# Gate as row dots on VectorE, maxima spread by one product, the last projection tile by tile, heads a step later

## The chip, the cores and the metric

The kernel runs on all 8 cores of one Trainium2 chip. The cores do not talk to each other; each works on its own share of the tokens. The time is that of the device, in microseconds, of the slowest core. Before the change it is 843.11 us, the median of 3 runs (842.21 to 843.41).

## The reference

One mixer layer of a hybrid backbone on 128 context tokens and 2048 latent tokens, with D = 1024:

```python
h = rmsnorm(x, norm_g) * (1 + scale) + shift          # shift, scale, gate = split(silu(c) @ w_ada + b_ada, 3)
q, k, v, o, z_a, g_if, u, v_b, z_b, g_a, g_b = split_cols(h @ w_in)
h_a = mlstm_bidir(q, k, v, g_if + b_if, C0, n0, m0)   # 4 heads of 256, both directions, chunks of 128
y_a = sigmoid(o) * h_a * silu(z_a)
y_b = u * spatial_gate(v_b, g_sgu, w_s, b_s) * silu(z_b)
merged = sigmoid(g_a) * (y_a @ w_proj_a) + sigmoid(g_b) * (y_b @ w_proj_b)
y = rmsnorm(x + gate * (merged @ w_out), norm_f)
```

The modulation (`shift`, `scale`, `gate`) has two versions: one from `c_ctx` for context tokens, one from `c` for latent tokens. In the mLSTM the exponents are stabilised by a running maximum per token, head and direction; the final context states are outputs too. All is float32.

## The kernel before

Each core owns two latent chunks (256 tokens) and 16 context tokens, 272 columns in all (`TOK`). Activations lie feature-major: 128 partitions x 8 feature tiles (`KT`) x tokens. A float32 product is made of three fast passes: each operand is split into a rounded high part and a low rest. For weights this is done on the fly: ScalarE rounds a unit of 128 x 1024 into `whi` (`split`, L659), VectorE subtracts into `wlo` (`split`, L1219), and TensorE multiplies (L882, L898, L921).

The program is a list of steps (`STEPS`), each a projection block of two or four weight units. SyncE's queue streams the units into a ring; a slot is loaded again when TensorE has used its unit (`w_used`). Order: `q`, `o`/`z`, `u`/`zb`, `ga`, `gb` (steps 0 to 27; results go to DRAM as `own_d`), then 28 `kv` steps in which each core builds the states of all foreign chunks, and from step 56 on (`LATE`) the late part: `vb` 0 to 3, `kT` 0 to 3, `v` 0 to 3, `pb` 0 and 1, `gate` 0, `pb` 2, `gate` 1, `pb` 3, `pa` 0 to 3, `out` 0 to 3.

All engines walk the same list. In step i TensorE makes the block of step i and then its hooks (`HOOKS[i]`): side products such as `mix` (spatial gate), `scores`, `heads` and `turn` of each head, `cscores`, `cden`, `cheads`, `ckeys`, `cstate` for the context. VectorE and ScalarE in their step i first evacuate the block of step i-1, then serve the hooks of step i-1, and then split the weights of step i+1 (`ahead`). So whatever stands before the splits in VectorE's step delays them. TensorE's side results use four banks; `take(b)` waits until the last use of bank b has been read.

Parts that the change touches:

- Gate: two steps of kind `gate` (L861 to L870) multiply the silu of `c` (parts in `few_c`) with the last third of `w_ada`, 16 products of 512 columns each; VectorE copies rows (L1303), and the hook `gate` turns them with 8 transposes (L1082) into `modT`.
- Maxima: at step LATE+2 VectorE makes `CM`, 4 rows (one per head) x 2 directions x 256, with scans (`own_maxima`, L1450 on). In `scores` of head h, TensorE spreads row h over 128 partitions: float32 products of `sel` with `CM`, one per direction (L1011). In the trace these are four records per head.
- Hooks: `mix` 0 to 3 stand behind `kT` 2, `mix` 4 to 7 behind `kT` 3, `scores` 0 behind `v` 0, and then a head each two steps; `scores` 3 behind `gate` 0, `heads` 3 behind `pb` 2, `turn` 3 behind `gate` 1.
- GpSimd's queue (the software queue, L590 on): after the last state is stored it issues the small tables `sel`, `wsT`, `wsC`, `trim`, then, each after a certain step, `bsr`, `uz` (own_d[2]), `qT` (own_d[0]), `Sh`, `gateA`, `mg_sum`, `ga_ring`. The semaphore `small` counts the first five.
- Tail: after `out` 3 (step 81) VectorE forms `yT` (L1344), ScalarE squares (L726), TensorE sums with ones (L1187), VectorE and GpSimd make the root, TensorE spreads it (L1191), VectorE scales by root and `norm_f` (L1728), and SyncE stores.

## Time and profile before

| | us |
|---|---|
| median of 3 runs | 843.11 |
| profiled execution, its own time | 843.68 |
| span of its slowest core (core 2) | 842.1 |
| spans of the 8 cores | 838.4 to 842.1 |
| TensorE busy | 811.6 |
| VectorE busy | 407.6 |
| ScalarE busy | 276.2 |
| GpSimd busy | 76.2 |

The profile is of one execution. The span runs from the first to the last instruction of a core; the program's own time is a little longer. Names: PE is TensorE, PEld its weight loads, DVE VectorE, ACT ScalarE, POOL GpSimd, SP SyncE; a q behind a name is that engine's sequencer. L921 is line 921 of the kernel. Operands stand as out<-in. Two tensors that share a place are shown by one name: `uz`, `yT` and `yblo` share one, `mg_sum` is shown as `mglo_raw`, `gateA` as `yahi_raw`, `haT` as `yalo_raw`, `hn` is its own. A matmul's duration holds its latency; how far apart products start tells what one costs. The "idle" of an engine is the time just before an instruction, with what ended it behind an arrow.

### The profile page before, as it was taken

The page shows a single profiled execution, that of the slowest core. Times are in us where ns is not written, and L with a number is a line of the kernel's source. Part 1 is how long each engine was busy: PE and PEld are TensorE (multiplying, and loading weights), DVE is VectorE, ACT ScalarE, POOL GpSimd, SP SyncE. Part 2 cuts the span into 40 slices and gives each one's busy share as a digit, 9 for nine tenths or more (in the row PEclk, how much of TensorE's full clock was granted, in tenths as well). Part 3 has the DMA queues.
Part 4 walks back from the last instruction along what each step waited for, and adds up shares of the span by engine and source line. Part 5 has one row for each costly group of instructions (what it writes and reads, how often), then busy time and mean ns, then how long its engine had stood idle before and what let it go on. Part 6 is the DMA issues. An engine that isn't in the chain of part 4 may idle for free.

```text
span 842.1 us, 13180 instructions; the slowest of 8 cores (838.4 to 842.1 us)
## 1 busy us (share of the span) xinstructions
PE 811.6 (96%) x5054; PEld 732.8 (87%) x5054; DVE 407.6 (48%) x686; ACT 276.2 (33%) x403; POOL 76.2 (9%) x77
## 2 busy tenths in 40 slices
PE   3799999999999999999999999999999999999995
PEld 1499999999998888888888888888999999988994
DVE  2566979967342215312422232322533557577763
ACT  1256777675331103111310130111334332235240
POOL 1024533300000000000000000000100000000011
PEclk9789999999999999999999999999999999999997
DMA  8999867646660003100310030002395542356641
GB/s 252 330 272 281 245 220 221 190 141 191 168 187 1 1 0 101 51 1 1 101 51 0 1 100 26 1 0 73 114 310 171 182 128 82 123 172 225 201 131 53
DMA packets 30445, 107.32 MB, mean 127 GB/s; under 512 B 3612, under 2 KB 3868, under 8 KB 29616
## 3 DMA queue, kind: packets, MB, share of 16 engines
q1 hardware_dynamic: 26784, 90.44, 34.8%
q0 software_dynamic: 3312, 14.78, 5.2%
q10 hardware_dynamic: 288, 1.26, 0.7%
q8 instruction: 41, 0.67, 0.3%
...
## 4 chain that ended last, share of the span: by engine, by line
PE 89%; DMA 4%; DVE 3%; SPq 2%; issue 1%; ACT 1%; POOLq 0%; DVEq 0%; ACTq 0%; POOL 0%
PE blk L882 37%; PE blk L921 29%; PE blk L898 8%; PE side L997 5%; DMA mod_b<-w_mod 2%; PE side L970 2%; SPq L479 1%; PE side L1037 1%; PE blk L854 1%; PE side L1035 1%; DMA hrem_raw<-x_rem 1%; PE side L1016 1%; DMA wlo_raw<-w_units 1%; PE side L1057 1%; ACT whi L659 1%
## 5 line engine op out<-in xcount | busy, mean ns | idle before, releaser
L882 PE MATMUL blk<-whi,hrem 128*128 128x512 f32 x896 | 283.1, 392 | 0.0
L882 PEld LDWEIGHTS blk<-whi,hrem 128*128 128x128 f32 x896 | 168.3, 188 | 36.2
L1219 DVE TENSOR_TENSOR wlo<-wlo_raw,whi 128x1024 fp32r<-128x1024 f32 x119 | 151.6, 1295 | 86.3 <-ACT whi L659 84.4
L882 PE MATMUL blk<-wlo,hrem 128*128 128x512 f32 x448 | 174.9, 390 | 0.0
L921 PE MATMUL blk<-hown,whi 128*128 128x272 f32 (+1 forms) x848 | 170.0, 296 | 0.0
L659 ACT ACTIVATE whi<-wlo_raw 128x1024 fp32r<-128x1024 f32 x119 | 122.1, 1051 | 79.4 <-DMA wlo_raw<-w_units 79.4
L921 PEld LDWEIGHTS blk<-hown,whi 128*128 128x128 f32 x848 | 136.5, 188 | 0.2
L1315 DVE SCALAR_TENSOR_TENSOR kslot<-blk,ew,kslot 128x256 fp32r<-128x256 f32 x56 | 27.0, 483 | 216.0 <-ACT vslot L710 216.0
L921 PE MATMUL blk<-hown,wlo 128*128 128x272 f32 (+1 forms) x424 | 127.6, 301 | 0.6 <-DVE stage L1310 0.6
L708 ACT ACTIVATE kslot<-blk,ew 128x256 fp32r<-128x256 f32 x56 | 26.6, 475 | 257.2 <-PE blk L882 242.0
L882 PEld LDWEIGHTS blk<-wlo,hrem 128*128 128x128 f32 x448 | 84.2, 188 | 17.1
L921 PEld LDWEIGHTS blk<-hown,wlo 128*128 128x128 f32 x424 | 79.8, 188 | 1.0 <-issue 0.7
L898 PE MATMUL blk<-whi,hown 128*128 128x256 f32 x384 | 69.9, 282 | 0.0
L898 PEld LDWEIGHTS blk<-whi,hown 128*128 128x128 f32 x384 | 59.4, 188 | 0.1
L898 PE MATMUL blk<-wlo,hown 128*128 128x256 f32 x192 | 54.0, 281 | 0.0
L997 PEld LDWEIGHTS side<-vslot,kslot 128*128 128x128 f32 x336 | 44.1, 190 | 2.3
L997 PE MATMUL side<-vslot,kslot 128*128 128x258 f32 x336 | 44.7, 282 | 0.0
L544 POOL TENSOR_TENSOR hrem_raw<-hrem_raw 128x1024 f32<-128x1024 f32 (+2 forms) x21 | 39.3, 1872 | 15.9 <-ACT hrem_raw L664 13.5
L898 PEld LDWEIGHTS blk<-wlo,hown 128*128 128x128 f32 x192 | 36.1, 188 | 0.0
...
L921 PE MATMUL blk<-hown,whi_end 128*128 128x272 f32 x144 | 27.6, 289 | 0.0
L699 ACT ACTIVATE stage<-blk 128x544 f32<-128x544 f32 x20 | 12.4, 622 | 40.0 <-PE blk L921 40.0
...
## 6 DMA issues: line engine op xcount, KB each, us to landing
...
```

The costliest lines, as they stand in the source:

```text
L479: sp.dma_start(w_mod_at(m), w_mod[m]).then_inc(m_loaded[m], 16)
L544: op = nc.gpsimd.tensor_tensor(lower, lower, upper, ALU.add)
L659: nc.scalar.activation(w_part(0, n), w_raw(n), ACT.Copy).then_inc(w_hi, 1)
L699: nc.scalar.activation(stage[n % 3], b[:, :, 0:TOK], ACT.Sigmoid).then_inc(stage_act if s.kind in BY_ACT else z_sig, 1)
L708: nc.scalar.activation(kslot[m % SLOTS][0], b[:, c, 0:DH], ACT.Copy, scale=ew[:, 2 * s.g + c, s.j:s.j + 1])
L882: last = nc.tensor.matmul(b[:, c, :], hrem[l][:, 2 * s.g + c, K, :], w_part(r, n)[:, k * 512:(k + 1) * 512], start=(K == 0 and q == 0), st ...
L898: last = nc.tensor.matmul(out, hown[l][:, K, lo:lo + P], w_part(r, n)[:, k * DH:(k + 1) * DH], start=(K == 0 and q == 0), stop=(K == KT - ...
L921: last = nc.tensor.matmul(b[:, f, 0:hi - lo], w_part(l, n)[:, k * DH + f * P:k * DH + (f + 1) * P], src[r][:, K, lo:hi], start=(K == 0 and ...
L970: last = nc.tensor.matmul(side[1][:, 0:w], few[:, at:at + P], src, start=(K == 0 and r == 1), stop=(K == KT - 1 and r == 0))
L997: last = nc.tensor.matmul(side01[:, a, 0:DV], kslot[m % SLOTS][l][:, a * P:(a + 1) * P], vslot[m % SLOTS][r], start=(c == 0 and q == 0), s ...
L1219: nc.vector.tensor_tensor(w_part(1, n), w_raw(n), w_part(0, n).bitcast(F32), ALU.subtract).then_inc(w_split, 1)
L1315: nc.vector.scalar_tensor_tensor(out=kslot[m % SLOTS][1], in0=b[:, c, 0:DH], scalar=ew[:, 2 * s.g + c, s.j:s.j + 1], in1=kslot[m % SLOTS][ ...
```

## The change

1. The two `gate` steps go, with their rows, transposes and 8 weight units of the SyncE stream. The third part of `w_ada` is laid out as 8 tiles of 128 output features x 1024 inputs (`w_gate`). GpSimd's queue loads them into four buffers in the places of `yT`/`uz` and `mg_sum`. The silu of `c` is stored to DRAM at the start and loaded in the late part into every partition (`csil_rows`, 8 KB each, in the place of `haT`). VectorE makes two dots per tile (one per version) with a summing operation, one tile in step LATE+2, two each in LATE+3, +4 and +5, one in LATE+6 (`GATE_DOTS`), after the splits of the step. `uz` and `mg_sum` are loaded only when their places are free.
2. The maxima are split into a rounded part (rows 0 to 3) and a rest (rows 32 to 35) in `CMs`, the other rows being zero; `sel` has ones at h and 32 + h and is rounded on VectorE in step LATE+2, after a wait for the five small tables. One product of 512 columns replaces the two float32 products per head.
3. Order: `kT` j and `v` j alternate. `mix` 0 to 3 and `scores` 0 stand behind `kT` 1 (step 62), `mix` 4 to 7 and `heads` 0 behind `v` 1, then a head each two steps; the turn of head 3 stands behind `pb` 2 with a whole step between it and `heads` 3. The input of `pa` is split in one part of 8 tiles instead of three parts.
4. The last `out` step makes its first feature tile completely and then its second; VectorE and ScalarE take them one by one. ScalarE weights `yT` by `norm_f` while the root is made, and VectorE scales two tiles at a time.
5. `load_x` of later units waits for the squares of earlier ones, with fewer semaphores; the modulation's units are waited for in pairs.

The core of the diff (inside `build`, indentation cut by eight):

```diff
--- before.py
+++ after.py
@@ -59,11 +60,10 @@
...
     order += [(k, j) for k in ("ga", "gb") for j in range(4)] + [("kv", h) for h in range(H)]
-    order += [(k, j) for k in ("vb", "kT", "v") for j in range(4)]
-    order += [("pb", 0), ("pb", 1), ("gate", 0), ("pb", 2), ("gate", 1), ("pb", 3)]
-    order += [(k, j) for k in ("pa", "out") for j in range(4)]
+    order += [("vb", j) for j in range(4)] + [(k, j) for j in range(4) for k in ("kT", "v")]
+    order += [(k, j) for k in ("pb", "pa", "out") for j in range(4)]
     for kind, j in order:
-        n = 4 if kind in ("gate", "kv") else 2
+        n = 4 if kind == "kv" else 2
         units = list(range(unit, unit + n))
         unit += n
         for g in range(REM // 2 if kind == "kv" else 1):
@@ -105,17 +105,21 @@
...
 HOOKS = {i: [] for i in range(len(STEPS) + 1)}
-_v = FIRST["v"]
 for _at, _name, _arg in [
-        (-2, "mix", 0), (-2, "mix", 1), (-2, "mix", 2), (-2, "mix", 3), (-1, "mix", 4), (-1, "mix", 5), (-1, "mix", 6), (-1, "mix", 7),
-        (0, "scores", 0), (0, "cscores", 0), (1, "heads", 0), (2, "scores", 1), (2, "turn", 0), (2, "cden", 0), (3, "heads", 1),
-        (4, "scores", 2), (4, "turn", 1), (4, "cheads", 0), (5, "heads", 2), (6, "scores", 3), (6, "turn", 2), (7, "heads", 3),
-        (8, "turn", 3), (8, "ckeys", 0), (9, "cstate", 0), (10, "gate", 0)]:
-    HOOKS[_v + _at].append((_name, _arg))
+        (6, "mix", 0), (6, "mix", 1), (6, "mix", 2), (6, "mix", 3), (6, "scores", 0),
+        (7, "mix", 4), (7, "mix", 5), (7, "mix", 6), (7, "mix", 7), (7, "heads", 0), (8, "turn", 0), (8, "scores", 1), (9, "heads", 1),
+        (10, "turn", 1), (10, "scores", 2), (11, "heads", 2), (11, "cscores", 0), (12, "turn", 2), (12, "scores", 3),
+        (13, "cden", 0), (13, "heads", 3), (14, "cheads", 0), (14, "turn", 3), (15, "ckeys", 0), (16, "cstate", 0)]:
+    HOOKS[LATE + _at].append((_name, _arg))
 Y_TILES = ((0, P), (P, 2 * P), (2 * P, TOK))
 Y_BANKS = (2, 0, 1)
-YA_AFTER = (("cheads", 0), ("turn", 2), ("turn", 3))
-YA_TILES = ((0, 4), (4, 6), (6, 8))
+YA_AFTER = (("turn", 3),)
+YA_TILES = ((0, 8),)
+GATE_DOTS = {2: [0], 3: [1, 2], 4: [3, 4], 5: [5, 6], 6: [7]}
+GATE_BUFS = 4
@@ -476,10 +487,12 @@
...
             for m in range(PER_PAIR * j, PER_PAIR * (j + 1)):
-                sp.dma_start(w_mod_at(m), w_mod[m]).then_inc(m_loaded[m], 16)
+                sp.dma_start(w_mod_at(m), w_mod[m]).then_inc(m_loaded[m // 2 if m < MOD_LATE else m - MOD_LATE // 2], 16)
...
         def load_x(u, k):
-            sp.dma_start(h_raw(1, u)[:, k, :, :], x_rem[2 * (u - 2) + k]).then_inc(x_loaded[u], 16)
+            if u >= 4 and k == 0:
+                sp.wait_ge(sq_done, u - 2)
+            sp.dma_start(h_raw(1, u)[:, k, :, :], x_rem[2 * (u - 2) + k]).then_inc(x_loaded[2 + u % 2], 16)
@@ -588,28 +603,45 @@
...
             pool.wait_ge(spilled[s], 16 * spills_before(s, len(FIRST_PART)))
+        def gate_load(k):
+            if k >= GATE_BUFS:
+                pool.wait_ge(gate_dots, k - GATE_BUFS + 1)
+            pool.dma_start(gate_w[k % GATE_BUFS], w_gate[k]).then_inc(gate_loaded[k % GATE_BUFS], 16)
         def after(step):
...
             pool.wait_ge(w_used, STEPS[LATE + step].units[-1] + 1)
+        pool.wait_ge(csil_stored, 16)
+        pool.dma_start(csil_rows, csil_d.rearrange("p k j -> (p k) j").unsqueeze(0).broadcast_to([P, D, 2])).then_inc(csil_loaded, 16)
         small = late_loaded["small"]
-        for place, source in ((sel[:, :, :], select), (wsT[:, :, :], ws_t), (wsC[:, :, :], ws_ctx), (trim[:, :, :], tri)):
+        for place, source in ((sel_raw[:, :, :], select), (wsT[:, :, :], ws_t), (wsC[:, :, :], ws_ctx), (trim[:, :, :], tri)):
             pool.dma_start(place, source).then_inc(small, 16)
+        gate_load(0)
+        gate_load(1)
         after(0)
         pool.dma_start(bsr[:, :, :], b_s).then_inc(small, 16)
+        gate_load(2)
         after(1)
-        pool.dma_start(uz[:, :, :], own_d[2]).then_inc(late_loaded["u"], 16)
+        gate_load(3)
+        pool.dma_start(qT[:, :, :], own_d[0]).then_inc(late_loaded["q"], 16)
         after(2)
-        pool.dma_start(qT[:, :, :], own_d[0]).then_inc(late_loaded["q"], 16)
+        pool.dma_start(Sh[0][:, :, :, :], state_d[0]).then_inc(sh_loaded[0], 16)
+        gate_load(4)
         after(3)
-        pool.dma_start(Sh[0][:, :, :, :], state_d[0]).then_inc(sh_loaded[0], 16)
+        gate_load(5)
+        gate_load(6)
+        pool.dma_start(Sh[1][:, :, :, :], state_d[1]).then_inc(sh_loaded[1], 16)
+        gate_load(7)
         pool.wait_ge(vms_done, 1)
         nc.gpsimd.tensor_tensor(vss[:, 1, :], vss[:, 1, :], neghalf[:, 0:1].broadcast_to([P, OWNC + 1]),
                                 ALU.pow).then_inc(vpow_done, 1)
+        pool.wait_ge(gate_dots, 6)
+        pool.dma_start(uz[:, :, :], own_d[2]).then_inc(late_loaded["u"], 16)
         after(5)
-        pool.dma_start(Sh[1][:, :, :, :], state_d[1]).then_inc(sh_loaded[1], 16)
-        after(6)
         pool.dma_start(gateA[:, :, :], own_d[1]).then_inc(late_loaded["o"], 16)
         after(7)
+        pool.wait_ge(gate_dots, KT)
         pool.dma_start(mg_sum[:, :, :], own_d[4]).then_inc(late_loaded["gb"], 16)
         after(8)
         for s in range(2):
@@ -720,10 +752,15 @@
...
             elif s.kind == "out":
-                act.wait_ge(y_made, s.j + 1)
                 if s.j >= 2:
                     act.wait_ge(ysum, s.j - 1)
-                nc.scalar.activation(zs[s.j % 2][:, :, :], yT[:, 2 * s.j:2 * s.j + 2, :], ACT.Square).then_inc(ysq_made, 1)
+                if s.j < 3:
+                    act.wait_ge(y_made, s.j + 1)
+                    nc.scalar.activation(zs[s.j % 2][:, :, :], yT[:, 2 * s.j:2 * s.j + 2, :], ACT.Square).then_inc(ysq_made, 1)
+                else:
+                    for f in range(2):
+                        act.wait_ge(y_made, s.j + f + 1)
+                        nc.scalar.activation(zs[1][:, f, :], yT[:, 2 * s.j + f, :], ACT.Square).then_inc(ysq_made, 1)
@@ -810,6 +845,11 @@
...
         evacuate(STEPS[-1])
+        act.wait_ge(ysq_made, 5)
+        for ft in range(KT):
+            last = nc.scalar.activation(yT[:, ft, :], yT[:, ft, :], ACT.Copy, scale=norm_f[:, ft:ft + 1])
+            if ft % 2:
+                last.then_inc(y_weighted, 1)
@@ -855,21 +895,23 @@
...
+        def last_products(s):
+            for f in range(2):
+                for uu, n in enumerate(s.units):
+                    pe.wait_ge(w_split, n + 1)
+                    for k in range(4):
+                        K = 4 * uu + k
+                        for q, (l, r) in enumerate(PASSES):
+                            last = nc.tensor.matmul(blk[s.p][:, f, 0:TOK], w_part(l, n)[:, k * DH + f * P:k * DH + (f + 1) * P],
+                                                    (mghi, mglo)[r][:, K, :], start=(K == 0 and q == 0), stop=(K == KT - 1 and q == 2))
+                last.then_inc(y_half, 1)
         def block_products(s, between):
             b = blk[s.p]
             if s.i >= 2:
                 pe.wait_ge(*block_read(STEPS[s.i - 2]))
-            if s.kind == "gate":
...
-            elif s.kind == "kv":
+            if s.kind == "kv":
                 if s.j == 0:
                     pe.wait_ge(h_ready, 1 + 2 * s.g + 2)
                 for uu, n in enumerate(s.units):
@@ -1006,10 +1051,9 @@
...
                     pe.wait_ge(late_loaded["q"], 16)
-                    pe.wait_ge(kT_made, 4)
-                for d in range(2):
-                    last = nc.tensor.matmul(out[:, d * OWN:(d + 1) * OWN], sel[:, h, :], CM[:, d, :], start=True, stop=True)
-                full(last, 2)
+                pe.wait_ge(kT_made, h + 1)
+                pe.wait_ge(cm_parts, 1)
+                full(nc.tensor.matmul(out[:, 0:2 * OWN], sel[:, h, :], CMs[:, :, :].rearrange("p d t -> p (d t)"), start=True, stop=True), 2)
                 out = take(0)
                 for c in range(OWNC):
                     for a in range(HT):
@@ -1181,8 +1220,8 @@
...
         for n, part in enumerate((yacc[:, 0, :], zs[1][:, 0, :], zs[1][:, 1, :])):
-            if n == 1:
-                pe.wait_ge(ysq_made, 4)
+            if n:
+                pe.wait_ge(ysq_made, 3 + n)
             for t, (lo, hi) in enumerate(Y_TILES):
                 last = nc.tensor.matmul(sums[t][0:hi - lo, 0:1], part[:, lo:hi], ones[:, 0:1], start=(n == 0), stop=(n == 2))
         last.then_inc(ycol, 1)
@@ -1335,16 +1371,22 @@
...
-                block_done(dve, s)
+                if s.j < 3:
+                    block_done(dve, s)
                 if s.j == 0:
                     dve.wait_ge(late_loaded["xown"], 16)
                 for f in range(2):
                     ft = 2 * s.j + f
+                    if s.j == 3:
+                        dve.wait_ge(y_half, f + 1)
                     for lo, hi, j in ((0, CTXO, 0), (CTXO, TOK, 1)):
                         last = nc.vector.scalar_tensor_tensor(out=yT[:, ft, lo:hi], in0=b[:, f, lo:hi],
                                                               scalar=modT[:, 2 * KT + ft, j:j + 1], in1=xown[:, ft, lo:hi],
                                                               op0=ALU.mult, op1=ALU.add)
-                last.then_inc(y_made, 1)
+                    if s.j == 3:
+                        last.then_inc(y_made, 1)
+                if s.j < 3:
+                    last.then_inc(y_made, 1)
@@ -1460,6 +1502,11 @@
...
+            then(nc.vector.memset(CMs_raw[:, :, :], 0.0))
+            then(nc.vector.tensor_copy(CMs[:, :, :], CMs_raw[:, :, :]))
+            dve.wait_ge(side_read[3], 1)
+            then(nc.vector.tensor_copy(CMs[0:H, :, :], CM))
+            nc.vector.tensor_tensor(CMs[32:SROWS, :, :], CM, CMs[0:H, :, :].bitcast(F32), ALU.subtract)
             for d in range(2):
                 nc.vector.tensor_tensor(cB[:, d * H:(d + 1) * H, :], LF[:, d, 0, :].unsqueeze(2).broadcast_to([P, H, CTXO]),
                                         cupto[:, d, :].unsqueeze(1).broadcast_to([P, H, CTXO]), ALU.mult)
@@ -1615,6 +1656,23 @@
...
+        def gate_dot(k):
+            dve.wait_ge(csil_loaded, 16)
+            dve.wait_ge(gate_loaded[k % GATE_BUFS], 16 * (k // GATE_BUFS + 1))
+            col = 2 * KT + k
+            if k:
+                dve.wait_ge(gate_dots, k)
+            for j in range(2):
+                last = nc.vector.scalar_tensor_tensor(out=gate_w[k % GATE_BUFS] if j else products, in0=gate_w[k % GATE_BUFS], scalar=1.0, in1=csil_rows[:, :, j],
+                                                      op0=ALU.mult, op1=ALU.mult, accum_out=modT[:, col, j:j + 1])
+            last.then_inc(gate_dots, 1)
+            if k == KT - 1:
+                dve.wait_ge(gate_dots, KT)
+                nc.vector.tensor_tensor(modT[:, 2 * KT:, :], modT[:, 2 * KT:, :], b_ada[:, 2 * KT:].unsqueeze(2).broadcast_to([P, KT, 2]),
+                                        ALU.add).then_inc(gate_dots, 1)
+                dve.wait_ge(gate_dots, KT + 1)
         def low_ya(n):
             lo, hi = YA_TILES[n]
             dve.sem_inc(ya32, 1)
@@ -1681,10 +1738,20 @@
...
                 own_maxima()
+                dve.wait_ge(late_loaded["small"], 16 * 5)
+                nc.vector.tensor_copy(sel[:, :, :], sel_raw[:, :, :]).then_inc(cm_parts, 1)
             if i == LATE + 3:
                 own_stabilisers()
             if i == LATE + 4:
                 context_stabilisers()
+            if i == LATE + 6:
+                dve.wait_ge(vpow_done, 1)
+                dve.wait_ge(late_loaded["small"], 16 * 5)
+                nc.vector.tensor_scalar(wss[:, :, 0:CTXO], wsC[:, :, :], vss[:, 1, OWNC:OWNC + 1], None, ALU.mult)
+                for c in range(OWNC):
+                    last = nc.vector.tensor_scalar(wss[:, :, CTXO + c * P:CTXO + (c + 1) * P], wsT[:, :, :], vss[:, 1, c:c + 1], None, ALU.mult)
+                last.then_inc(ws_scaled, 1)
             if i and STEPS[i - 1].kind == "pa":
                 merged_low(STEPS[i - 1])
             for name, arg in HOOKS.get(i - 1, []):
@@ -1696,23 +1763,17 @@
...
                         diagonal(u)
+            for k in GATE_DOTS.get(i - LATE, []):
+                gate_dot(k)
             for u in SCALED_AT[i]:
                 scale(u)
             if i == FIRST["kv"]:
                 chain_slots()
             for c in LOW_AT[i]:
                 low(c)
-            if i == FIRST["kT"] + 1:
+            if i == LATE + 5:
                 dve.wait_ge(vss_done, OWNC + 1)
                 nc.vector.tensor_scalar(vss[:, 1, :], vss[:, 0, :], 1.0 / D, EPS, ALU.mult, ALU.add).then_inc(vms_done, 1)
-            if i == FIRST["kT"] + 2:
...
@@ -1724,9 +1785,10 @@
...
         dve.wait_ge(ybcast, 1)
-        for ft in range(KT):
-            nc.vector.scalar_tensor_tensor(out=yT[:, ft, :], in0=yT[:, ft, :], scalar=norm_f[:, ft:ft + 1], in1=side[Y_BANKS[0]][:, P:P + TOK],
-                                           op0=ALU.mult, op1=ALU.mult).then_inc(y_scaled, 1)
+        for n in range(KT // 2):
+            two = yT[:, 2 * n:2 * n + 2, :]
+            dve.wait_ge(y_weighted, n + 1)
+            nc.vector.tensor_tensor(two, two, side[Y_BANKS[0]][:, P:P + TOK].unsqueeze(1).broadcast_to([P, 2, TOK]), ALU.mult).then_inc(y_scaled, 1)
 return nc
```

## Rows read from the trace of the kernel before

**Rows 1.** The page's first part: busy time, share, instructions.

```profile
PE 811.6 (96%) x5054; PEld 732.8 (87%) x5054; DVE 407.6 (48%) x686; ACT 276.2 (33%) x403; POOL 76.2 (9%) x77
```

**Rows 2.** Waits of TensorE from 610 us: total, times, longest.

```profile
PE side L1046 <- DVEq L1547: 0.7, 1, 0.7
PE side L1035 <- DVEq L1532: 0.6, 1, 0.6
```

**Rows 3.** Timeline of TensorE: start, duration; first gate product and what follows the last.

```profile
743.95 0.58 PE L869 MATMUL blk<-wlo,few 128*128 128x512 f32 x1
...
747.93 1.12 PE L1011 MATMUL side<-CM,sel 4*128 4x256 f32 x4
```

**Rows 4.** The chain that ended last: start, duration, what.

```profile
42.45 8.14 PE blk L854 x42
...
618.19 8.52 PE blk L898 x72
627.15 25.32 PE blk L921 x144
652.60 0.54 PE side L1057 x4
653.27 0.54 PE side L1057 x4
...
674.80 1.06 PE side L1011 x4
...
784.53 0.58 PE side L1082 x8
```

**Rows 5.** Timeline of GpSimd: issues of the first and the fifth small table.

```profile
606.55 0.51 POOL L596 DMA_DIRECT2D sel<-select  x1 [3.82 <-DMA state_d<-run_state]
...
608.68 0.54 POOL L598 DMA_DIRECT2D bsr<-b_s  x1
```

**Rows 6.** DMA issues from 590 to 830 us: size, median us to landing.

```profile
uz<-own_d POOLq DMA_DIRECT2D x1, 1088.0 KB, 14.7
yahi_raw<-own_d POOLq DMA_DIRECT2D x1, 1088.0 KB, 6.4
bsr<-b_s POOLq DMA_DIRECT2D x1, 544.0 KB, 11.6
```

**Rows 7.** Stretch 616 to 626 us: busy PE, PEld, DVE, ACT, POOL; clock, DMA share, GB/s.

```profile
616.00:626.00 10.00, 10.00 (x87) 9.85 (x86) 2.30 (x7) 1.93 (x3) 0.53 (x1) 1.00 1.00 332
```

**Rows 8.** Timeline of VectorE from 590 to 662 us.

```profile
611.10 1.23 DVE L1219 TENSOR_TENSOR wlo<-wlo_raw,whi 128x1024 fp32r<-128x1024 f32 x1 [2.95 <-ACT whi L659]
...
618.04 0.24 DVE L1475 TENSOR_TENSOR em<-side,MS 128x8 f32<-128x8 f32 x2 [2.09 <-PE side L1169]
...
645.97 2.36 DVE L1219 TENSOR_TENSOR wlo<-wlo_raw,whi 128x1024 fp32r<-128x1024 f32 x2 [5.89 <-ACT whi L659]
...
653.31 0.50 DVE L1562 SCALAR_TENSOR_TENSOR yacc<-side,cst,bsr 128x272 f32<-128x272 f32 x1 [4.02 <-PE side L1057]
653.92 0.44 DVE L1565 TENSOR_TENSOR uz<-uz,yacc 128x272 f32<-128x272 f32 x1
```

**Rows 9.** VectorE's groups by line and shape: busy, mean ns, idle before.

```profile
L1372 DVE SCALAR_TENSOR_TENSOR run_state<-side,cst,run_state 128x514 f32<-128x514 f32 x28 | 20.9, 746 | 5.4 <-PE side L997 4.7 <-DVE run_state L1358 0.7
...
L1390 DVE SCALAR_TENSOR_TENSOR LF<-GS,AB 128x68 f32<-128x68 f32 x2 | 0.4, 226 | 2.2 <-ACT AB L784 2.2
```

**Rows 10.** Stretch 48 to 50 us, columns as in rows 7.

```profile
48.00:50.00 2.00, 2.00 (x16) 2.00 (x16) 0.40 (x1) 0.00 (x0) 1.86 (x2) 0.87 1.09 358
```

**Rows 11.** Timeline of VectorE in the tail.

```profile
827.79 1.16 DVE L1344 SCALAR_TENSOR_TENSOR yT<-blk,modT,qT 128x16 f32<-128x16 f32 x4 [4.90 <-PE blk L921]
...
836.34 3.36 DVE L1728 SCALAR_TENSOR_TENSOR yT<-yT,cst,side 128x272 f32<-128x272 f32 x8 [1.98 <-PE side L1191]
```

**Rows 12.** Timeline of TensorE in the tail: the sums of squares.

```profile
829.90 1.97 PE L1187 MATMUL side<-cst,zs 128*128 128x1 f32 x12 [1.74 <-ACT zs L726]
```

**Rows 13.** Timeline of VectorE near 741 us: a two-input operation out of PSUM.

```profile
741.22 0.71 DVE L1327 TENSOR_TENSOR mglo_raw<-mglo_raw,blk 128x544 f32<-128x544 f32 x1
```

100 lines of the change are left out of this document (40 added, 60 removed).

## The prediction

> **What bounds the kernel now.** Read the page's busy shares first: TensorE is busy 96% of the span [rows 1]. Idle time of another engine therefore costs nothing, and a change pays only if it takes work or a wait off TensorE, or shortens the two ends of the program. Read next who waited for whom on TensorE in the last part: between 610 us and the tail there are only two waits of size, 0.7 us before the turning of head 3 and 0.6 us before the heads' products [rows 2]. So everything that VectorE, ScalarE, GpSimd and the queues do from 610 to 827 us is hidden, and what matters of the change is whether it stays hidden. The chain of waits gives the length of each step there: 8.5 us for a `vb` or `v` step, 25.32 / 3 = 8.44 us for a `kT` step, 8.96 us from the start of step 59 (the last `vb`) to the next one, with its side products [rows 4]. Last, the DMA windows: from 616 to 626 us all queues together are at share 1.00 and 332 GB/s [rows 7]. That stretch is the one into which the change puts its new transfers.
>
> **What is taken off TensorE.** (a) The two gate steps. One goes from 743.95 to 747.93, 3.98 us for 16 products [rows 3]; two are 7.96 us. Their turning is 0.58 us [rows 4]. (b) The two waits of 0.7 and 0.6 us: after the change a whole `pb` step (48 products) stands between the heads and the turn of head 3, where a gate step of 3.98 us stood, and the scores of head 3 are no longer behind weights that are used up in 3.98 us for four units. I count both as gone, 1.3 us; if they stay, that is the loss. (c) The maxima: four products of 1.06 us per head in all [rows 4] become one of 512 columns in one pass. The gate products have 512 columns and come each 3.98 / 16 = 0.25 us, so 4 x 0.81 = 3.3 us. (d) The tail. VectorE's last four results take 1.16 us [rows 11] and two of them now lie under the second half's products: -0.55. ScalarE squares half as much afterwards: -0.3. TensorE then adds 6 products instead of 12 of its 1.97 us [rows 12]: -1.0. The last scaling is 3.36 us in eight operations [rows 11]; a two-input operation with 544 elements out of PSUM takes 0.71 [rows 13], and four come 0.64 apart: 2.6, so -0.8. Weighting by norm_f on ScalarE has from 829 to 836 us for some 3 us of work and costs nothing. Together -2.6. Sum of the gains: 7.96 + 0.58 + 1.3 + 3.3 + 2.6 = 15.8 us.
>
> At the front, the silu in two steps and the waits on pairs of modulation units lie in a stretch that waits for transfers, and `load_x`'s new wait is for squares made three steps earlier: nothing. The CM parts (memset, two copies, one subtraction) fall in VectorE's idle time from 608 to 611 us: nothing.
>
> **What is added: a wait ahead of the splits of step 59.** In step 58 VectorE now waits for all five small transfers, because it rounds `sel`, and only then splits the weights of step 59. Behind that wait in VectorE's queue stand exactly these two splits, and TensorE waits for the first of them. In the profile VectorE made them from 611.10 on, and TensorE needed the first at 618.19 [rows 4, 8]. The last of the five transfers, `bsr`, was issued at 608.68 and took 11.6 us: it landed at 620.3 [rows 5, 6]. So even with no new traffic this wait ends 2.1 us after TensorE's need. The change puts ahead of `bsr`, in the same queue, the silu rows spread over 128 partitions (128 x 8 KB = 1.05 MB) and two gate rows of weights (0.52 MB each): 2.1 MB. Bounds: the total over all queues stays 332 GB/s, and the weights' own total is the same, so at least 2.1 / 0.332 = 6.3 us, landing at 626.6; if the software queue gets only half the rate, 12.6 us, landing at 632.9. I take 629, a little nearer the lower end, because once TensorE stands still no more weights are asked for. Add the copy of `sel` (0.6) and one split (1.2; two take 2.36 in rows 8): TensorE starts step 59 at 630.9 instead of 618.19. Stall 12.7 us, bounds 10.3 and 16.5.
>
> The Trainium skill, "DMA: Bandwidth & Descriptors", section "Queues, rings and completion order", says that each DMA engine takes turns between the queues that have work. By that rule the landing would be at the upper end as long as weights are queued; no row here separates the queues.
>
> **The clock after that stall.** At the start, products of the projection kind began at 42.45 us and the granted clock was still at its lower level of 1.2 GHz until about 48.5: the stretch 48 to 50 us has 0.87 [rows 4, 10]. Such a restart costs half of 6 us, 3 us; not less than 0, and 2.6 is what I take. Step 59 then ends at 630.9 + 8.96 + 2.6 = 642.5; steps 60, 61, 62 (`kT`, `v`, `kT`: 8.44, 8.5, 8.44) end at 667.9, and four mixes, 0.67 apart [rows 4], at 670.6.
>
> **VectorE's queue from there.** Price of a dot: an operation of this form takes 226 ns for 68 elements and 746 for 514 [rows 9], slope 1.17 ns, so 1.34 us for 1024; two of them and the writing of two sums: 2.8 us, bounds 2.5 (1.23 as a split) and 5. Second split done 632.0; dot 0 634.8; own stabilisers, six short operations of which the first two take 0.24 [rows 8], 1.4 in all: 636.2; splits 638.6; dots 1, 2 644.2; context stabilisers 0.7, splits 2.4, dots 3, 4: 652.9; splits, dots 5, 6: 660.9. TensorE needs the splits at 642.5, 650.9 and 659.4 and gets them in time. Then the mean square, the power on GpSimd and `v`'s copy: 662.2. Only now is `uz` loaded, as its place held gate weights. In the profile such a load took 6.4 to 14.7 us [rows 6]; I take 8, landing at 670.2. Mix 0 starts there (VectorE is free at 668.5, after dot 7), each mix takes 1.15 us, and the third frees its bank at 670.2 + 2.3 + 0.5 = 673.0 [rows 8]. The scores of head 0 now stand directly behind the mixes and take that bank: they start at 673.1, not 670.6. That is a wait of 2.5 us, bounds 1 and 9. Without the change's waits they would have started at 618.19 + 8.96 + 8.44 + 8.5 + 8.44 + 2.7 = 655.2, so all three costs together are 17.9 us (12.7 + 2.6 + 2.5, rounded).
>
> From there on, VectorE has per step at most about 8.5 us of work against 8.9 to 16 on TensorE, and the weights' queue is lighter by 4 MB: I cost it at nothing; if a step is late, it is some 0.5 us at the first `pa` step, where one ya part of eight tiles replaces three.
>
> **Sum.** 17.9 - 15.8 = +2.1 us. The profiled execution took 843.7 us for a span of 842.1; it would be 845.8 with a span of 844.2. The median of the runs is 843.1, 0.6 below, so I forecast 845.1 us.
>
> **Rivals.** (A) The small transfers land sooner. Mechanism: the added 2.1 MB run beside `bsr`, not ahead of it, and the stall is short. For it: `bsr` and the twice as large `uz`, issued one after the other, landed at 620.3 and 624.3, so transfers overlap. Against it: share 1.00 in that stretch. It decides from a landing before 627; at 623 the stall is 6.7 us, the later waits shift with it, and the time is about 839. This is the case on the faster side. Its limit is a landing at 620.3: some 836.
> (B) A dot costs twice as much. The sum with a pair at 5.0 us: splits for steps 61 and 62 come 2 and 4 us late, the scaled weights 5 us late, mix 0 at 686 us: +16, about 861. Against it is that 68 elements of two SBUF inputs took 226 ns, which is the full rate; but no operation of the profile also sums. The Trainium skill, "Vector Engine (DVE) Microarchitecture Reference", section "Points that are easy to get wrong", says that this form with two SBUF sources that are not bf16 halves its throughput; the trace disagrees for the form without a sum.
> (C) `uz` late, or gate weights late inside VectorE's queue. With 14.7 us for `uz` the wait is 9 us: 852. For it: `gateA` follows it in the queue at once. Against: outside the full stretch such loads took 6.4.
>
> **Chances and range.** Forecast (its own range 840 to 850) 0.50, A 0.20, B 0.15, C 0.15. The forecast's 2.0 us are hardly more than what a measurement tells from no change, 0.2% or 1.7 us; of its 0.50, 0.08 is faster, 0.17 the same, 0.25 slower. A gives 0.18 faster and 0.02 same, B 0.15 slower, C 0.13 slower and 0.02 same: faster 0.26, same 0.21, slower 0.53. Range 837 to 859: A and C lie in it, most of B outside.
>
> **What would show it.** In TensorE's waits of the changed kernel: one of 10 to 17 us at the projection line near 618 us, released by VectorE's split; on VectorE an idle time before the copy of `sel`, ended by a transfer; the granted clock below 1 behind it; the first scores' product waiting some 2 us for the third mix; no waits before head 3 and its turn; the page's projection products without the gate line, TensorE busy some 11 us less. The forecast is wrong if the stall is under 8 us (then A), or if the dots' line shows a mean above 2 us (then B).

## The result, and the profile after

| | before | after |
|---|---|---|
| median of the runs, us | 842.66 (841.87 to 843.41) | 861.12 (856.32 to 892.55) |
| ratio to before, 95% interval | | 1.021 (1.018 to 1.024) |
| profiled execution: its time, span of its slowest core | 843.7, 842.1 | 858.0, 856.3 |
| TensorE busy | 811.6 | 806.1 |
| software queue, q0 | 14.78 MB | 20.10 MB |

The change makes the kernel about 2% slower, where 845.1 us was forecast, 2.0 us more than before, and 837 to 859 was the range. In some executions, here the one of 892.55 us, some of the cores have a lower granted clock and the time is some per cent longer; the ratios, and the times of the experiments below, leave these out, and the other three of the changed kernel took 856.3, 858.0 and 864.2 us.

The first view is the list of TensorE's waits in the whole changed kernel (what waited, what released it: total, times, longest). It answers to [rows 2].

```profile
...
PE blk L940 <- DVE wlo L1258: 12.4, 1, 12.4
PE side L1056 <- DVE yacc L1609: 7.0, 1, 7.0
PE side L1108 <- DVE hn L1590: 3.4, 1, 3.4
PE side L1230 <- DVE yacc L1785: 2.6, 1, 2.6
...
PE blk L966 <- DVE wlo L1258: 0.7, 1, 0.7
```

In the profile of before the late part had waits of 0.7 and 0.6 us. Both are gone (no line for the heads' products or the turn), and there are three new ones: 12.4 us at step 59 for VectorE's split, 7.0 us at the first spread of maxima (L1056) for the third mix, and 3.4 us at the context's scores (L1108) for the end of head 2. The 2.6 of L1230 is in the tail and was there before.

The second view is the chain that ended last (start, duration, what); it answers to [rows 4].

```profile
610.02 16.79 DMA bsr<-b_s
627.25 1.22 DVE wlo L1258
628.60 10.79 PE blk L940 x72
...
644.11 10.27 DMA wlo_raw<-w_units
...
662.70 8.67 DMA uz<-own_d
...
674.89 0.76 PE side L1056
675.65 3.71 PE side L1060 x8
679.36 9.27 PE blk L940 x72
...
752.37 3.34 PE side L1108 x16
755.71 7.87 PE blk L966 x48
...
838.23 6.07 PE blk L906 x48
```

Read it downward. Between 610 and 744 us the chain leaves TensorE for a transfer three times, where the chain of before was all TensorE's from 600 to 744 us. The last small table is issued at 610.02 and lands 16.79 us later; the split stands behind it; then TensorE makes the 72 products of step 59 in 10.79 us, not 8.52 [rows 4]. The same slowing follows the other waits: 8 score products take 3.71 us, where they took 1.92 in the profile of before, the context's 16 take 3.34 (1.69 before), and the 48 of the next `pb` step 7.87 (6.05 in its later steps). The windows show the clock behind it. Columns: busy us of TensorE, its weight loads, VectorE, ScalarE, GpSimd; granted clock, DMA share, GB/s.

```profile
620.00:630.00 10.00, 1.40 (x6) 1.43 (x7) 3.10 (x4) 1.06 (x1) 0.00 (x0) 0.50 0.98 334
630.00:640.00 10.00, 10.00 (x74) 10.00 (x73) 9.58 (x19) 0.72 (x3) 0.53 (x1) 0.84 0.59 184
...
670.00:680.00 10.00, 5.11 (x13) 3.99 (x14) 7.40 (x18) 3.15 (x7) 0.00 (x0) 0.54 0.44 151
680.00:690.00 10.00, 10.00 (x85) 10.00 (x83) 4.31 (x8) 1.15 (x2) 0.53 (x1) 0.95 0.14 33
750.00:760.00 10.00, 7.63 (x37) 7.66 (x38) 5.08 (x14) 2.21 (x3) 0.00 (x0) 0.66 0.01 2
```

In each stretch with a wait the granted clock is at its lower level (0.50, 1.2 GHz) for a while. In the first the DMA share is 0.98 although TensorE makes almost no products: the transfers themselves are what is waited for. On VectorE the same place looks like this (idle time before an instruction and its releaser in brackets); it answers to [rows 8, 9].

```profile
626.90 0.42 DVE L1742 CAST sel<-sel_raw 36x512 fp32r<-36x512 f32 x1 [16.62 <-DMA bsr<-b_s]
...
629.52 1.21 DVE L1667 SCALAR_TENSOR_TENSOR kT<-yT,yalo_raw 128x1024 f32<-128x1024 f32 x1
630.66 0.08 DVE L1667 DVE_READ_ACCUMULATOR kT<-yT,yalo_raw 128x1 f32 x1
...
671.47 0.50 DVE L1609 SCALAR_TENSOR_TENSOR yacc<-side,cst,bsr 128x272 f32<-128x272 f32 x1 [2.56 <-DMA uz<-own_d]
```

VectorE idles 16.62 us in front of the small copy of `sel`. The dots themselves are short: 1.21 us, and the read of the sum starts 1.14 us after the dot does. At the first mix VectorE waits 2.56 us for `uz`: that is only part of the 7.0 us for which TensorE waits there. VectorE was free for the mix at 668.9, and TensorE had come to the scores at 667.9.

**The sum over the trace.** The chain has the first `vb` step at these places, in after and then in before:

```profile
588.17 8.52 PE blk L940 x72
```

```profile
590.16 8.52 PE blk L898 x72
```

The profiled core of after was 1.99 us ahead there, so step 59 was due at 618.19 - 1.99 = 616.2, and the first scores at 616.2 + 37.0 (the steps as in the prediction) = 653.2. They started at 674.89: 21.7 us lost, as 12.4 (wait), 2.3 (10.79 against 8.52) and 7.0 (wait). The half clock behind them adds 3.71 - 1.92 and 9.27 - 8.53, 2.5 us. The context's scores add 3.4 + 1.65 + 1.8 = 6.9 us. Losses 31.1. Gains: gate steps and turning 8.5, two waits 1.3, maxima 2.5 and tail 2.4 (both measured below), together 14.7. 842.1 - 2.0 + 31.1 - 14.7 = 856.5, against a span of 856.3.

### The profile page after: what moved, and what is told of

Its sections match the earlier page's. It is cut to its first block, busy times and chain, and to the rows that moved or that the text cites. A ratio compares the mean times of both kernels' runs of the same rounds, so it can differ in the third digit from the quotient of the medians.

```text
span 856.3 us, 13106 instructions; the slowest of 8 cores (847.1 to 856.3 us)
## 1 busy us (share of the span) xinstructions
PE 806.1 (94%) x5002; PEld 729.7 (85%) x5002; DVE 417.5 (49%) x706; ACT 272.6 (32%) x401; POOL 82.0 (10%) x87
## 3 DMA queue, kind: packets, MB, share of 16 engines
q0 software_dynamic: 4656, 20.10, 7.1%
## 4 chain that ended last, share of the span: by engine, by line
PE 84%; DMA 7%; DVE 2%; SPq 2%; issue 2%; ACT 1%; POOL 0%; DVEq 0%; POOLq 0%; ACTq 0%
PE blk L924 36%; PE blk L966 28%; PE blk L940 5%; PE side L1042 5%; DMA mod_b<-w_mod 2%; DMA bsr<-b_s 2%; PE side L1015 2%; SPq L490 2%; PE side L1081 2%; DMA wlo_raw<-w_units 2%; PE side L1079 1%; PE side L1060 1%; PE blk L894 1%; DMA uz<-own_d 1%; PE blk L906 1%
## 5 line engine op out<-in xcount | busy, mean ns | idle before, releaser
L1258 DVE TENSOR_TENSOR wlo<-wlo_raw,whi 128x1024 fp32r<-128x1024 f32 x111 | 141.9, 1301 | 63.9 <-ACT whi L691 61.0
L966 PE MATMUL blk<-hown,whi 128*128 128x272 f32 (+1 forms) x848 | 169.9, 296 | 0.0
L966 PEld LDWEIGHTS blk<-hown,whi 128*128 128x128 f32 x848 | 136.5, 188 | 0.3
L691 ACT ACTIVATE whi<-wlo_raw 128x1024 fp32r<-128x1024 f32 x111 | 114.6, 1052 | 66.6 <-DMA wlo_raw<-w_units 66.5
L966 PE MATMUL blk<-hown,wlo 128*128 128x272 f32 (+1 forms) x424 | 127.8, 302 | 0.5 <-DVE stage L1346 0.5
L940 PE MATMUL blk<-whi,hown 128*128 128x256 f32 x384 | 72.9, 290 | 12.4 <-DVE wlo L1258 12.4
L966 PEld LDWEIGHTS blk<-hown,wlo 128*128 128x128 f32 x424 | 79.8, 188 | 1.0 <-issue 0.6
L940 PEld LDWEIGHTS blk<-whi,hown 128*128 128x128 f32 x384 | 61.8, 196 | 12.7 <-issue 12.6
L557 POOL TENSOR_TENSOR hrem_raw<-hrem_raw 128x1024 f32<-128x1024 f32 (+2 forms) x21 | 38.9, 1854 | 13.7 <-ACT hrem_raw L696 11.4
L966 PE MATMUL blk<-hown,whi_end 128*128 128x272 f32 x144 | 27.5, 289 | 0.0
L731 ACT ACTIVATE stage<-blk 128x544 f32<-128x544 f32 x20 | 12.4, 618 | 37.1 <-PE blk L966 36.9
```

The lines of the kernel that those rows point to most:

```text
L557: op = nc.gpsimd.tensor_tensor(lower, lower, upper, ALU.add)
L691: nc.scalar.activation(w_part(0, n), w_raw(n), ACT.Copy).then_inc(w_hi, 1)
L940: last = nc.tensor.matmul(out, hown[l][:, K, lo:lo + P], w_part(r, n)[:, k * DH:(k + 1) * DH], start=(K == 0 and q == 0), stop=(K == KT - ...
L966: last = nc.tensor.matmul(b[:, f, 0:hi - lo], w_part(l, n)[:, k * DH + f * P:k * DH + (f + 1) * P], src[r][:, K, lo:hi], start=(K == 0 and ...
L1258: nc.vector.tensor_tensor(w_part(1, n), w_raw(n), w_part(0, n).bitcast(F32), ALU.subtract).then_inc(w_split, 1)
```

## The experiments

Theory: three waits make the loss, each with an own cause in the order of the work (the small tables ahead of the splits; the mixes behind late dots and weights; the context's scores behind head 2), and what the change takes off TensorE is real. Rivals: the work of the dots on VectorE is too much; or the added transfers take their time wherever the waits stand.

### The copy of `sel` behind the scaled weights, a_sel_late

```diff
             own_maxima()
-            dve.wait_ge(late_loaded["small"], 16 * 5)
-            nc.vector.tensor_copy(sel[:, :, :], sel_raw[:, :, :]).then_inc(cm_parts, 1)
...
             last.then_inc(ws_scaled, 1)          # i == LATE + 6
+            nc.vector.tensor_copy(sel[:, :, :], sel_raw[:, :, :]).then_inc(cm_parts, 1)
```

> The changed kernel, but sel is rounded on VectorE in step LATE+6, behind the wait for the small tables that stands there already, not in step LATE+2 ahead of the splits. Theory (the wait ahead of the splits costs 12.4 us, and the lower clock behind it 2.3 us more): the wait of TensorE at the vb line near 616 us is gone, no other as long takes its place, and the time falls from 858 by 12 to 15 us, to 843 to 846. Rival 1 (VectorE is overloaded by the dots, and the wait for bsr only hid it): waits of TensorE for splits appear in the next steps, and the time stays above 853. Rival 2 (the weights for step 59 would have been late anyway in the full DMA stretch): the wait stays above 5 us, released by a transfer of weights.

Measured: 849.0 and 849.1 us (the changed kernel 856.3, 858.0, 864.2); with two runs no ratio is given. The wait of step 59 is gone: on no core is a wait in front of a `vb` or `v` step longer than 1.6 us. But not all of its 12 us came back. The list of TensorE's waits:

```profile
PE blk L966 <- DVE wlo L1258: 5.6, 3, 4.5
PE side L1056 <- DVE yacc L1609: 3.4, 1, 3.4
PE side L1108 <- DVE hn L1590: 3.2, 1, 3.2
```

New waits of 5.6 us for splits (L966) stand behind it. VectorE now waits for gate tiles (`DMA yT<-w_gate`, 9.9 us in two waits), and the splits stand behind those dots. The cause of the first wait is confirmed, its price was partly a loan: 7 to 9 us came back against the two shorter runs of the changed kernel, not 12 to 15. Rival 1 named these waits for splits; on three cores they are 4.8 to 5.6 us in all, but the time is below its 853.

### Context scores ahead of head 2, b_cscores_first

```diff
-        (10, "turn", 1), (10, "scores", 2), (11, "heads", 2), (11, "cscores", 0), (12, "turn", 2), ...
+        (10, "turn", 1), (10, "scores", 2), (11, "cscores", 0), (11, "heads", 2), (12, "turn", 2), ...
```

> The changed kernel, but in the hooks of step LATE+11 cscores 0 stands ahead of heads 2, not behind it. Theory (cscores takes bank 3, which heads 2 has just filled, so TensorE waits for VectorE's whole division: 3.4 us, and the lower clock behind it costs 1.7 us in cscores and 1.8 us in the pb step): the wait at the cscores line is gone and the time falls by 5 to 7 us, from 858 to 851 to 853. Rival (heads 2 would wait for VectorE in its place, since its banks are read by the context's part): a wait of 2 us or more at the heads' line, and less than 2 us gained.

Measured: 851.98 us (851.75 to 853.42), ratio 1.0097 (1.0061 to 1.0132). The list of waits has no line for L1108, and the stretch that had clock 0.66 is at full clock:

```profile
750.00:760.00 10.00, 10.00 (x69) 9.24 (x67) 7.05 (x19) 0.24 (x1) 0.00 (x0) 1.00 0.28 76
```

Its chain has the context's scores and the `pb` step behind them at their old lengths:

```profile
743.59 1.69 PE side L1108 x16
...
751.45 6.05 PE blk L966 x48
```

These are the terms of the 6.9 us in the sum; the medians differ by 6.0 us (852.0 against 858.0). In the changed order `cscores` takes a side bank that `heads` 2 has just filled, so TensorE waits until VectorE has read the head; before, `cscores` stood behind `scores` 0 and had no such neighbour.

### Both, ab

> Both edits, sel late and cscores first. Theory (the costs add up, as each wait stands on TensorE's path by itself): 858 - 14 - 6 = 838, 836 to 841. What is left over the sum of the gains is the wait of the first scores for the third mix and for uz, some 4 to 8 us with the clock. Rival (one hides the other): 843 or more.

Measured: 843.02 and 841.09 us, ratio 0.9981 (0.9944 to 1.0018), from two runs. With both repaired the kernel is where it was before; the 836 to 841 expected were missed, and the gain is still not there. TensorE's waits and VectorE's, in the late part:

```profile
PE side L1056 <- DVE yacc L1609: 6.5, 1, 6.5
PE blk L966 <- DVE wlo L1258: 4.0, 3, 2.9
```

```profile
DVE kT L1667 <- DMA yT<-w_gate: 8.7, 2, 4.7
DVE wlo L1258 <- ACT whi L691: 6.4, 2, 6.2
```

So what is late next is the dots' own data: gate tiles that are issued behind `qT` and `Sh`. That the order of issue is the reason is tried in the last experiment.

### `uz` early, gate tiles in the places of `gateA` and `mg_sum`, abu

```diff
-        gate_w = [... for t in (yT, mg_sum) for b in range(2)]
+        gate_w = [... for t in (gateA, mg_sum) for b in range(2)]
...
         after(1)
+        pool.dma_start(uz[:, :, :], own_d[2]).then_inc(late_loaded["u"], 16)
         gate_load(3)
```

> Both edits, and the gate weights go to the places of gateA and mg_sum, so that uz is loaded near 611 us as in the kernel before; gateA is loaded behind dot 6. Theory (the first scores wait for the third mix because uz is issued only at 662.7 us): that wait falls from 7.0 us to 1 us (VectorE's time for three mixes) plus what the last dot delays mix 0, at most 3 us; the clock stays at its upper level; time 829 to 834, faster than the kernel before by 1% or more. Rival (VectorE's dots in steps 61 and 62 are what delays the mixes, not uz): the wait stays above 3 us and the time is as in the run with the two edits.

Measured: 845.8 us (845.54 to 846.26, 7 runs), ratio 1.003 (1.0009 to 1.005). Missed: instead of 829 to 834 us, the early `uz` made it 3 to 5 us slower than `ab`. No wait for `uz` is left, and the wait at the first scores fell from 6.5 to 4.2 us; but VectorE's wait for gate tiles rose, and the splits behind it (TensorE's wait below):

```profile
DVE kT L1667 <- DMA yahi_raw<-w_gate: 11.5, 2, 7.8
```

```profile
PE blk L966 <- DVE wlo L1258: 9.1, 3, 8.0
```

The wait at the first scores stays above 3 us on nearly every core, as the rival said: with `uz` there in time, VectorE goes from its last dot straight to the mixes, so what is left is its own queue. The stretch 620 to 640 us has DMA share 1.00 and 339 GB/s. The issues of 590 to 690 us (size, median us to landing) say how full it is:

```profile
uz<-own_d POOLq DMA_DIRECT2D x1, 1088.0 KB, 24.0
qT<-own_d POOLq DMA_DIRECT2D x1, 1088.0 KB, 30.9
...
Sh<-state_d POOLq DMA_DIRECT2D x2, 514.0 KB, 25.0
```

The gate tiles took 17.7 and 19.8 us to land (medians of the two pairs of buffers), against 15.7 and 17.0 in `ab`. `uz` was 1.1 MB in the wrong place.

### Short dots, c_short_dots, and short dots without their transfers, d_no_traffic

Both run the changed kernel's order. The first makes each dot over 64 of the 1024 inputs; the second also loads only those 64 columns of each gate tile and of the silu rows. So both leave out most of the gate.

```diff
-    scalar_tensor_tensor(out=gate_w[...] if j else products, in0=gate_w[...], scalar=1.0, in1=csil_rows[:, :, j], ...)
+    scalar_tensor_tensor(out=(...)[:, 0:64], in0=gate_w[...][:, 0:64], scalar=1.0, in1=csil_rows[:, 0:64, j], ...)
```

> The changed kernel with dots over 64 of the 1024 inputs (so the gate is wrong); all transfers stay. It prices VectorE's time for the dots (16 operations of 1.2 us) by itself. Theory (the 12.4 us wait at step 59 comes from the transfers ahead of bsr, not from the dots): that wait stays at 11 to 13 us; the wait of the first scores for the third mix falls from 7.0 us to 2 to 4 us, because two dots less stand ahead of uz's issue and one ahead of mix 0; time 852 to 855. Rival (VectorE's work for the dots is the cost): both waits shrink and the time is below 848.

> As c_short_dots, and also the gate weights and the silu rows are loaded for 64 of 1024 inputs only, so 5 MB of new traffic are gone, while the wait for the small tables stays where it is. Theory (of the 12.4 us, what bsr costs without new traffic is 2 to 4 us, the rest is the 2.1 MB ahead of it): the wait at step 59 falls to 2 to 6 us, the first scores wait at most 4 us, and the time is 842 to 846, since cscores still waits behind heads 2. Rival (bsr is late for another reason, as the new transfers run beside it): the wait at step 59 stays above 9 us.

One run each: 871.8 and 850.09 us. In the first, cores 0 and 1 began step 56 some 17 us behind the others (at 606.5 and 605.5 us, against 588.4 to 589.3; their granted clock from 100 to 200 us was 0.81, that of the others 1.00), which has nothing to do with the dots. So its time says nothing; the waits of each core can be read all the same. From the lists of TensorE's waits, all eight cores (median, lowest to highest, us):

| kernel | step 59, for the split | first scores, for the third mix | other splits (L966) |
|---|---|---|---|
| after | 12.7 (9.7 to 13.7) | 3.5 (2.2 to 7.0) | 0.7 |
| c_short_dots | 13.2 (9.6 to 13.7) | 2.1 (1.6 to 3.3) | 0.7 |
| d_no_traffic | 6.1 (0.6 to 7.1) | 1.6 (1.6 to 4.0) | 0.7 |
| a_sel_late | at most 1.6 | 5.7 (3.4 to 6.8) | 1.6 (0.7 to 5.6) |
| b_cscores_first | 12.3 (8.4 to 13.5) | 1.7 (1.6 to 6.8) | 0.7 |
| ab | at most 1.3 | 5.9 (4.4 to 6.9) | 1.7 (0.9 to 4.0) |
| abu | at most 1.0 | 3.9 (3.0 to 4.3) | 6.9 (5.5 to 9.1) |
| h_queue_order | at most 0.5 | 2.8 (2.5 to 3.1) | 0.7 (0.7 to 1.1) |

The table tells the theories apart at step 59. Making the dots nearly free leaves it untouched (13.2 against 12.7), so the dots' work is not its cause. Taking their transfers away takes 6.6 us off, which is near 2.1 MB at 332 GB/s, 6.3 us; but the run also takes away the two tiles issued right behind `bsr`, so the agreement does not prove that only what stands ahead counts. The other 6.1 us are the place of the wait itself: on the slowest core VectorE still idles 10.3 us for `bsr`, with 0.13 MB of new transfers ahead of it.

At the first scores the table does not price the dots. The median falls from 3.5 to 2.1 us with short dots, but it is 1.7 in `b_cscores_first`, which changes nothing ahead of this place: executions differ by more than that. The second kernel's time was expected at 842 to 846 and was missed by 4 us; its wait at step 59 was 7.0 on that core, above the 2 to 6 expected, which is 1 us of the miss, and the rest is not explained. On single cores of `a_sel_late`, `ab` and `abu` TensorE also waits up to 2.8 us for a small table of VectorE (L1215) that is in no column.

The table shows one thing more: the wait at the first scores spreads from 2.2 to 7.0 us over cores that do the same work. On four of them it is 2.2 to 2.5, on the others 4.4 and more, and the kernel takes as long as its slowest core, which is the one with 7.0.

### The other half alone: maxima, tail and modulation waits on the kernel before, g_before_2and4

The kernel before with parts 2, 4 and 5 of the change; the gate steps and the order of the hooks stay as they were.

```diff
-                for d in range(2):
-                    last = nc.tensor.matmul(out[:, d * OWN:(d + 1) * OWN], sel[:, h, :], CM[:, d, :], start=True, stop=True)
-                full(last, 2)
+                pe.wait_ge(cm_parts, 1)
+                full(nc.tensor.matmul(out[:, 0:2 * OWN], sel[:, h, :], CMs[:, :, :].rearrange("p d t -> p (d t)"), start=True, stop=True), 2)
```

> The kernel before with only parts 2, 4 and 5 of the change: maxima spread by one product (sel rounded behind the wait for the small tables in step kT+2), the last projection tile by tile, the semaphores merged. Theory: the four spreads take 0.25 us each in place of 1.06 (3.3 us less), the tail 2.3 to 2.6 us less: 5.6 to 5.9 us, 842.8 to 837. Rival (VectorE's added rounding work delays steps near 610 us, or the merged waits cost at the start): 840 or more.

Measured: 839.43 us (9 runs, 837.73 to 842.01), ratio 0.9962 (0.9948 to 0.9975). In the chain, the first score products of heads 0 and 1 of this kernel, and then those of the kernel before:

```profile
675.04 1.92 PE side L1046 x8
...
702.30 1.92 PE side L1046 x8
```

```profile
675.86 1.92 PE side L1016 x8
...
703.73 1.92 PE side L1016 x8
```

From head to head 27.26 us instead of 27.87, 0.61 less, and from head 1 to 2 it is 0.62: 2.5 us for four heads. A product of 512 columns costs 1.06 - 0.62 = 0.44 us where 0.25 was counted. The tail, from TensorE's last product to the end of the span, is 837.5 - 825.53 = 12.0 us against 842.1 - 827.70 = 14.4: 2.4 us. In the spans it is 4.6 us less (4.7 in the median core: 835.4 against 840.1), in the runs 2.8 us between the medians; the profiled execution of before lay 1.4 us above its median. The gain is real and smaller than the 5.6 to 5.9 expected; how much of the span's 4.6 us is the profiled execution of before being a long one cannot be told.

### The software queue in the order of need, h_queue_order

Starting from `ab`: silu rows and gate tiles 0 to 3 ahead of the small tables, tiles 4 to 7 next, then `qT`, `uz`, `Sh`; two dots in each of the steps LATE+2 to LATE+5. Nothing is left out.

```diff
-GATE_DOTS = {2: [0], 3: [1, 2], 4: [3, 4], 5: [5, 6], 6: [7]}
+GATE_DOTS = {2: [0, 1], 3: [2, 3], 4: [4, 5], 5: [6, 7]}
...
+        for k in range(GATE_BUFS):
+            gate_load(k)
         small = late_loaded["small"]
...
-        gate_load(0)
-        gate_load(1)
         after(0)
         pool.dma_start(bsr[:, :, :], b_s).then_inc(small, 16)
-        gate_load(2)
-        after(1)
-        gate_load(3)
+        for k in range(GATE_BUFS, KT):
+            gate_load(k)
         pool.dma_start(qT[:, :, :], own_d[0]).then_inc(late_loaded["q"], 16)
-        after(2)
+        pool.wait_ge(gate_dots, 6)
+        pool.dma_start(uz[:, :, :], own_d[2]).then_inc(late_loaded["u"], 16)
         pool.dma_start(Sh[0][:, :, :, :], state_d[0]).then_inc(sh_loaded[0], 16)
...
```

> The run ab with another order in the software queue: the silu rows, four gate tiles, then the small tables, then the other four gate tiles, qT, uz, Sh 0, Sh 1; two dots in each of the steps LATE+2 to LATE+5. Nothing is left out. Theory (in ab VectorE waits 8.7 us for gate tiles that stand behind qT and Sh in the queue, and uz comes last): these waits shrink to under 4 us in all, uz lands before 655 us, the first scores wait 1 to 2 us, no wait for splits above 1 us; the time is 830 to 834, against 843 of the kernel before. Rival (the stretch from 608 to 650 us is simply full: 6.5 MB through this queue beside the weights take their time in any order): VectorE still waits for tiles more than 6 us, TensorE waits for splits 3 us or more, time 838 or more.

Measured: 836.43 us (833.75 to 837.09, 6 runs), ratio 0.9919 (0.9902 to 0.9935): the only version here that is faster than the kernel before by more than 0.5%, by 5.8 us in the medians, and 22 us under the 858.0 of the changed kernel. The 830 to 834 expected were missed. TensorE's waits in the late part, and VectorE's for gate tiles:

```profile
PE side L1049 <- DVE yacc L1602: 2.6, 1, 2.6
PE blk L959 <- DVE wlo L1251: 1.1, 2, 0.7
```

```profile
DVE kT L1660 <- DMA yT<-w_gate: 6.3, 2, 5.9
```

No wait for splits over 0.7 us is left. VectorE's waits for tiles are 6.3 us, not under 4: the rival's sign. But 5.9 of them stand before the first dot, behind splits that were already made, and TensorE does not wait for splits or reach the rival's 838 us. `uz` lands at 651.3, before 655 as expected; the first scores wait 2.5 to 3.1 us on the eight cores, where 1 to 2 was expected. Yet no byte is saved against `ab`: the stretches 620 to 640 and 640 to 660 us both have share 1.00, at 331 and 333 GB/s. The tables take longer to land (`bsr` 21.3 us, 19.9 in `ab`), `uz` lands in 10.4, and nothing waits for them. The chain has what remains:

```profile
658.01 3.71 PE side L1053 x8
661.72 9.45 PE blk L933 x72
```

After the 2.6 us of the first scores TensorE is at half clock once more: 1.8 and 0.9 us.

## Why the prediction was right or wrong

The side was right (slower) and the size was not: 845.1 us forecast, a median of 861.1 measured, outside the range. Of the four runs two are just inside it (856.3 and 858.0), but the loss is 13.7 us or more where 2.0 was forecast. Two steps failed above all: "From there on ... I cost it at nothing", which was 6.9 us, and the wait of the first scores with the clock behind it, forecast at 2.5 us and measured at 9.5 on the slowest core. Step by step:

**Bound and cover.** TensorE still bounds: 94% busy. That the question is only "whether it stays hidden" was right, and three times it did not.

**Taken off TensorE, 15.8 forecast, 14.7 found.** Gate steps, turning and the two waits: as forecast. Maxima: 3.3 forecast (4 x 0.81 is 3.2), 2.5 measured; the term took the start-to-start distance of a product inside a row of its kind as the price of a single one. Tail 2.6 forecast, 2.4 measured. TensorE's busy time fell by 5.5 us and not by the 11 foretold, as products at the lower clock are busy longer.

**The stall at step 59: mechanism confirmed, its size partly by luck.** 12.7 forecast, 12.4 measured, with the transfer, the idle time before the copy of `sel` and the split where they were foretold. The landing was taken as 629; the trace has 626.8, which is 628.8 in the other profile's time. Its two parts were off in opposite directions: without new traffic the forecast had 3.9 us (2.1, the copy, one split) and `d_no_traffic` shows 6.1; for the traffic it had 8.7 and taking it away gives 6.6. One thing was left out: GpSimd issues three more transfers ahead of `bsr`, and from its first issue to that of `bsr` it takes 3.9 us instead of 2.1 [rows 5]. The Trainium skill, "DMA: Bandwidth & Descriptors", section "Queues, rings and completion order", has each DMA engine take turns between queues that have work; by that the landing would have been at the upper end, 632.9. The measured landing is below it, and taking the traffic away saves 6.6 us, near the price at the full rate of all queues and not twice that. Once TensorE stands, few weights are asked for, so the runs do not contradict the rule; none of them shows how the engines divided their time between the queues.

**The clock after it: confirmed.** 2.6 forecast, 2.3 measured. But it was priced behind one wait alone. The lower clock stood behind the shorter waits too: 2.2 us on core 4 of the changed kernel (its 8 score products take 3.60 us), 2.6 in the last experiment, 3.4, and 7.0. The forecast itself had a wait of 2.5 us at the scores and priced no clock behind it: 2.5 us missing.

**The first scores' wait: place right, size missed.** 2.5 forecast (bounds 1 and 9), 7.0 on the core that sets the time, 2.2 to 2.5 on four others. The step that failed is VectorE's queue up to the first mix. In the forecast's time (1.99 us added) `uz` was issued at 664.7 and landed at 673.4, 2.5 and 3.2 us later than the 662.2 and 670.2 foretold, and TensorE was there at 669.9, 0.7 sooner than the 670.6. The three mixes took 0.6 us more than foretold: 3.2 + 0.7 + 0.6 is the 4.5 us between 2.5 and 7.0. In the chain, a weights' unit was asked for at 644.11 and took 10.27 us, VectorE had to split it first, and dots 5 and 6, and with them `uz`, ran late. The forecast had no term for the weights' own transfers, which share the full queues. `uz` is not all of it: VectorE waited 2.56 us for it, which leaves, as an estimate, 4.4 us that its own late queue would have cost in any case; `abu`, without a wait for `uz`, has 4.2. It was also one number for a kernel that is as slow as its slowest core. On cores 4 and 7, where the wait is the 2.2 us that was about forecast, VectorE does not wait for `uz` at all, so there the number was met by luck.

**"From there on ... I cost it at nothing": failed, 6.9 us.** The forecast compared the sum of VectorE's work per step with TensorE's and found room; it names no row for that. The wait at `cscores` is not of that kind: it comes from the order of two hooks and one side bank, and was to be found by writing down, for each `take`, which hook filled that bank last. Swapping the two hooks removed it.

**Rivals.** A (the tables land sooner): fell, the stall was 12.4. B (a dot at half rate): fell. The dot with its sum runs at 1.14 us per 1024 elements from start to read, 1.11 ns per element. The forecast's own case against B was weaker than it looks: its 746 ns are for an operation that reads a side bank in PSUM, and in 226 ns for 68 elements much can be fixed time [rows 9]. The Trainium skill, "Vector Engine (DVE) Microarchitecture Reference", section "Points that are easy to get wrong", has this form at half throughput with two SBUF sources that are not bf16; with float32 sources and a sum, these traces show 1.21 us for 1024, the duration of a plain split of the same size (1.22), so the measurement decides. C (`uz` or gate weights late inside VectorE's queue): held in part. In the changed kernel `uz` is 2.6 of the 7.0 us; with the first wait repaired, waits for gate tiles and for the splits behind them are a good part of the loss (`ab`, `abu`).

**What adds up to the miss** of 12.1 us in the spans (856.3 against 844.2 foretold): scores' wait 4.5, half clock behind it 2.5, context scores 6.9, smaller gains 1.1, less 2.0 by which the profiled core was ahead and 0.6 from the stall and its clock: 12.4. Why the profiled cores differ by 2.0 us at step 56 was not looked into.

**What stays open.** Why only some cores have the long wait at the first scores. The trace ties it to one unit of weights asked for near 644 us: on the cores with 7.0, 6.1, 5.5 and 4.4 us of wait it stands in the chain with 10.3, 9.4, 8.5 and 8.0 us, on three of the others with 7.8, 7.8 and 6.4. What made it late was not isolated. Nor was it tried to take the transfers behind `bsr` away and leave those ahead of it. How much of the last version's gain comes from the order of the transfers and how much from the dots two per step was not taken apart.
